# Two halves of 128 tokens per pair of weight tiles behind the delta rule, one expert's weights kept resident, and two norms joined

## The diff under test

From the output projection of the delta rule on, a pair of weight tiles is used twice: `half_columns` and `half_rows` first multiply tokens 0 to 127 with both tiles, then tokens 128 to 255 with both, and release each tile only after its second use. Squares, sums, square roots, reciprocals and the passes on VectorE run on one half at a time, and the sums of a half are issued between matmuls of the other half's product. ScalarE applies the channel gain of a norm while it reads the product's bank. Both `ple_w` products are issued between the group norm's steps. In the attention, the scores, softmax, transposes and values of the first 128 queries, and then of the second 128, are issued between the products of the last q tile and of the gates, four heads or two at a time. Dense products and the rest have four banks each. The output is stored by halves.

Ahead of that: expert 16's three tiles are loaded before the expert loop into SBUF outside the ring and stay there until it is computed; the ring carries the other 31. The lora tile's load is issued before the last expert's rows are stored. The source of the clearing store is a small tile. The final norm of the first block and the first norm of the second block take their sums in one pass: the second norm's variance is the sum of the squares with the final gain, times the square of the first norm's reciprocal root; the final norm's own output is written later.

The diff, cut to its core:

```diff
+        RESIDENT = 16
+        resident = work[:, work_size - 2 * SLOT:]
+        resident_down = work[:, 0:SLOT]
+        mo.update(carve([("yg", 4096), ("comb", 2048)], at=work_size - 2 * SLOT))
+        assert 6168 + 4608 + 2300 <= work_size - 2 * SLOT
+        resident_loaded = sem("resident_loaded")
...
             body(1, 1)
-            with eng.Fori(1, EXPERTS // 2) as i:
+            with eng.Fori(1, RESIDENT // 2) as i:
                 body(2 * i, 0)
                 body(2 * i + 1, 1)
+            body(RESIDENT, 0, stays=True)
+            with eng.Fori(RESIDENT // 2, EXPERTS // 2 - 1) as i:
+                body(2 * i + 1, 1, later=True)
+                body(2 * i + 2, 0, later=True)
+            body(EXPERTS - 1, 1, later=True)
 
...
-        def ple_tiles(l):
-            post_tile(f"ple_w{l}", (0, 2 * D, P, 2, a["ple_w_2"][l].rearrange("(c p) n -> p c n", p=P)))
-            square(f"ple_gate{l}_", a["ple_gate_2"][l], 2)
 
         post_tile("lora", (0, 512, P, DC, cols(a["a_w1_2"][0], 0, 64)), (512, 512, P, DC, cols(a["a_a1_2"][0], 0, 64)),
                   (1024, D, 64, 1, a["a_w2_2"][0].unsqueeze(1)), (2048, D, 64, 1, a["a_a2_2"][0].unsqueeze(1)))
         for i, name in enumerate("rkvg"):
             square(f"rwkv_{name}", a["a_w_in_2"][0, i], 2)
+        post_tile("ple_w", *[(2 * D * l, 2 * D, P, 2, a["ple_w_2"][l].rearrange("(c p) n -> p c n", p=P)) for l in range(2)])
         square("rwkv_out", a["a_w_out_2"][0], 2)
-        ple_tiles(0)
+        square("ple_gate0_", a["ple_gate_2"][0], 2)
         square("kv", a["kv_w_2"], 4)
         square("b_in", a["b_w_in_2"][0], 4)
         square("b_out", a["b_w_out_2"][0], 2)
-        ple_tiles(1)
+        square("ple_gate1_", a["ple_gate_2"][1], 2)
 
         C, NC = 64, T // 64
...
+            bank = banks.open(pe, "rms5")
+            before = sum(RMS_PARTS[:5])
+            for g, (buf, parts) in enumerate(((sq, (1, 2)), (conv, (3, 3)))):
+                for c in range(DC):
+                    if c in (0, DC // 2):
+                        pe.wait_ge(rms_squares, before + parts[c // (DC // 2)])
+                    last = pe.matmul(bank[:, g * T:(g + 1) * T], ones, buf[:, c, :], start=(c == 0), stop=(c == DC - 1))
...
+            def embed(l):
+
+                for i in range(4):
+                    bank = wide.open(pe, f"pe{l}_{i}")
+                    for j in range(2):
+                        f = 2 * i + j
+                        for c in range(2):
+                            last = pe.matmul(bank[:, j * T:(j + 1) * T], ple_w[:, l, c, f * P:(f + 1) * P], pt[:, l, c, :], start=(c == 0), stop=(c == 1))
+                    last.then_inc(*wide.filled())
...
+            embed(0)
             pe.wait_ge(*X.at("centred_sq"))
-            bank = banks.open(pe, "gvar")
+            bank = side.open(pe, "gvar")
...
+            embed(1)
+            release_tile()
+            for t in range(TT):
+                pe.wait_ge(*W.at(f"gn_rstd{t}"))
+                for i in range(2):
+                    bank = side.open(pe, f"gb{t}{i}")
+                    for f in range(4):
+                        at = 2 * (t * DC + 4 * i + f)
+                        last = pe.matmul(bank[:, f * P:(f + 1) * P], tmp[0][:, 64 * at:64 * at + P], ident, start=True, stop=True)
+                    last.then_inc(*side.filled())
...
+            def half_columns(name, h, j, rhs, out, aside=None, later=None):
+
+                w = slot(slot_of[name] if h else use_tile(name))
+                bank = wide.open(pe, f"{out}{h}{j}")
+                for f in range(4):
+                    for c in range(DC):
+                        last = pe.matmul(bank[:, f * P:(f + 1) * P], w[:, c, f * P:(f + 1) * P], rhs[:, c, HALVES[h]], start=(c == 0), stop=(c == DC - 1))
+                    if f == 3:
+                        last.then_inc(*wide.filled())
+                    if f == 1 and aside:
+                        aside()
+                    if f == 2 and later:
+                        later()
+                if h:
+                    release_tile()
+
+            def half_rows(name, h, j, rows, out, aside=None):
+
+                w = slot(slot_of[name] if h else use_tile(name))
+                bank = wide.open(pe, f"{out}{h}{j}")
+                for c in range(DC):
+                    last = pe.matmul(bank[:, :], rows[:, c, HALVES[h]], w[:, c, :], start=(c == 0), stop=(c == DC - 1))
+                    if c == 3 and aside:
+                        aside()
+                last.then_inc(*wide.filled())
+                if h:
+                    release_tile()
+
+            def sums(k, h):
+
+                pe.wait_ge(*Z.at(f"sq{k}_{h}"))
+                bank = side.open(pe, f"rms{k}_{h}")
+                for c in range(DC):
+                    last = pe.matmul(bank[:, 0:P], ones, z_sq[:, c, HALVES[h]], start=(c == 0), stop=(c == DC - 1))
+                last.then_inc(*side.filled())
+
+            def rotate(name, src, evac, h):
+
+                for i in range(2):
+                    pe.wait_ge(*wide.emptied(f"{evac}{h}{i}"))
+                    bank = side.open(pe, f"{name}{h}{i}")
+                    pe.matmul(bank[:, :], con("rot"), src[:, 4 * i:4 * i + 4, HALVES[h]], start=True, stop=True).then_inc(*side.filled())
+
...
-            pe.wait_ge(*W.at("y"))
-            project_all("rwkv_out", chunks(w_["lw"], 8), "ro")
-            pe_rms(7, [[chunks(tmp[1], 8)[:, c, :] for c in range(DC)]])
...
-            ple(0, W.at("attn_in"))
-            pe_rms(9, [[chunks(sq4, 8)[:, c, :] for c in range(DC)]])
-            pe.wait_ge(*Y.at("hkv"))
-            hkv, hq = chunks(z["hkv"], 8), chunks(z["hq"], 8)
-            project_all("kv", hkv, "kk")
...
+            pe.wait_ge(*W.at("y0"))
+            half_columns("rwkv_out0", 0, 0, y8, "ro")
+            half_columns("rwkv_out1", 0, 1, y8, "ro")
+            pe.wait_ge(*W.at("y1"))
+            half_columns("rwkv_out0", 1, 0, y8, "ro", lambda: sums(7, 0))
+            half_columns("rwkv_out1", 1, 1, y8, "ro")
+            pe.wait_ge(*W.at("x1_0"))
+            half_columns("ple_gate0_0", 0, 0, xv, "pg0_", lambda: sums(7, 1))
+            half_columns("ple_gate0_1", 0, 1, xv, "pg0_")
+            pe.wait_ge(*W.at("x1_1"))
+            half_columns("ple_gate0_0", 1, 0, xv, "pg0_", lambda: sums(8, 0))
+            half_columns("ple_gate0_1", 1, 1, xv, "pg0_", None, lambda: sums(9, 0))
+            pe.wait_ge(*Y.at("hkv_0"))
+            half_columns("kv0", 0, 0, hkv, "kk", lambda: sums(8, 1))
+            half_columns("kv1", 0, 1, hkv, "kk", None, lambda: sums(9, 1))
+            pe.wait_ge(*Y.at("hkv_1"))
+            half_columns("kv0", 1, 0, hkv, "kk")
+            half_columns("kv1", 1, 1, hkv, "kk")
+            half_rows("kv2", 0, 0, hkv, "vv", lambda: rotate("kr", kt, "kk", 0))
+            half_rows("kv3", 0, 1, hkv, "vv")
+            half_rows("kv2", 1, 0, hkv, "vv", lambda: rotate("kr", kt, "kk", 1))
+            half_rows("kv3", 1, 1, hkv, "vv")
+            pe.wait_ge(*Y.at("hq_0"))
+            half_columns("b_in0", 0, 0, hq, "qq")
+            half_columns("b_in1", 0, 1, hq, "qq")
+            pe.wait_ge(*Y.at("hq_1"))
+            half_columns("b_in0", 1, 0, hq, "qq", lambda: rotate("qr", qt, "qq", 0))
+
+            first, second = HALVES
...
-            for hh in range(8):
-                diff_scores(hh)
-                if hh in (2, 4, 6):
-                    gate(hh // 2)
-                if hh >= 2:
-                    diff_turn(hh - 2)
-            diff_turn(6)
-            diff_turn(7)
-            for h2 in range(4):
...
+
+            def middle_of_gates():
+                turn_first(1)
+                scores_second(2)
+                scores_second(3)
+                values_first(0)
+                values_first(1)
+
+            def last_of_gates():
+                head_sums(0)
+                turn_second(0)
+                turn_second(1)
+                head_scales(0)
+
+            half_columns("b_in1", 1, 1, hq, "qq", scores_of_first_half)
+            half_columns("b_in2", 0, 0, hq, "gg", lambda: rotate("qr", qt, "qq", 1))
+            half_columns("b_in3", 0, 1, hq, "gg", scores_of_second_half)
+            half_columns("b_in2", 1, 0, hq, "gg", middle_of_gates)
+            half_columns("b_in3", 1, 1, hq, "gg", last_of_gates)
+            turn_second(2)
+            turn_second(3)
+            values_second(0)
+            pe.wait_ge(*Y.at("ot_0"))
+            half_columns("b_out0", 0, 0, ot, "bo", lambda: values_second(1))
+            half_columns("b_out1", 0, 1, ot, "bo", lambda: head_sums(1), lambda: head_scales(1))
+            pe.wait_ge(*Y.at("ot_1"))
+            half_columns("b_out0", 1, 0, ot, "bo", lambda: sums(10, 0))
+            half_columns("b_out1", 1, 1, ot, "bo")
+            pe.wait_ge(*Y.at("x4_0"))
+            half_columns("ple_gate1_0", 0, 0, xv, "pg1_", lambda: sums(10, 1))
+            half_columns("ple_gate1_1", 0, 1, xv, "pg1_")
```

(171 more changed lines are left out.)

618 lines of the change are left out of this document (328 added, 290 removed), and 1 row of the table mo.

## The computation

```python
# first block, end
ys  = (silu(xb @ w_gate[e]) * (xb @ w_up[e])) @ w_down[e]        # for each of 32 experts, top 2 per token
x   = rms_norm(x + g_f * combine(ys), final_norm_g)

# second block, layers i = 0, 1
xn = rms_norm(h, norm_pre[i])
# i = 0: delta rule over 256 tokens, then a group norm per head of 64
y  = (group_norm(delta(...)) * lnx_g + lnx_b + bonus) * silu(g) @ a_w_out      # 1024 x 1024
# i = 1: attention with two softmax maps per head, 8 heads, queries in blocks of 128
kv = rms_norm(h, kv_norm) @ kv_w                                  # 1024 x 2048, k gets a partial rotation
qg = xn @ b_w_in                                                  # 1024 x 2048, q gets it too
o  = (softmax(s1) - lam * softmax(s2)) @ v                        # causal
y  = (rms_norm_per_head(o) * (1 - lam_init) * silu(gate)) @ b_w_out
# both
h = h + rms_norm(y, norm_post[i])
h = h + rms_norm(sigmoid(h @ ple_gate[i]) * (p[i] @ ple_w[i]), ple_norm[i])
```

## The kernel as it stood

| | us |
|---|---|
| median of 3 runs (lowest, highest) | 1453.52 (1451.19, 1457.12) |
| profiled execution: its own time, its span | 1450.96, 1448.8 |
| busy: TensorE matmul, VectorE, ScalarE | 1173.2, 427.1, 231.1 |
| expert loop, first matmul to last | 264.20 to 766.05 |
| final norm and first norm of the second block, first square to last gain | 789.23 to 813.92 |
| group means' matmuls begin, output projection begins | 1064.58, 1086.47 |
| output projection ends, first ple_gate begins (7.07 us of ple_w product in it) | 1116.54, 1130.06 |
| first ple_gate ends, kv product begins | 1158.45, 1189.80 |
| b_in tiles 0 and 1 end, b_out begins | 1281.72, 1355.67 |
| b_out ends, second ple_gate begins (7.07 us of ple_w product in it) | 1384.03, 1397.54 |
| second ple_gate ends, end of the span | 1425.93, 1448.8 |

### Its profile

How to read it: one execution, slowest core, us unless ns; L and a number is a source line. 1 busy time by engine, 2 the same in 40 slices (tenths; PEclk the granted TensorE clock), 3 DMA queues, 4 the chain that set the end, 5 groups by cost and what they waited for, 6 DMA issues and landing times. The chain is left out here.

```text
span 1448.8 us, 17188 instructions
## 1 busy us (share of the span) xinstructions
PE 1173.2 (81%) x7198; PEld 755.9 (52%) x7198; DVE 427.1 (29%) x917; ACT 231.1 (16%) x421; POOL 41.9 (3%) x45
## 2 busy tenths in 40 slices
PE   5999675678878777878783599999779949998895
PEld 2786565222222222222222387689778837576874
DVE  1347424210110001010102623865550240246122
ACT  2041212000000000000001210423111110026121
POOL 0000000100000000000001100000000000000000
PEclk9999786799999999999996799999889969999897
DMA  9946814499999999999995044310013313332110
GB/s 368 330 152 216 312 58 166 194 420 428 426 427 426 428 428 427 427 427 427 426 386 178 33 147 143 116 59 3 3 45 106 126 58 116 116 117 87 55 62 29
DMA packets 75706, 322.44 MB, mean 223 GB/s; under 512 B 9216, under 2 KB 10240, under 8 KB 63104
## 3 DMA queue, kind: packets, MB, share of 16 engines
q1 hardware_dynamic: 72512, 311.10, 54.3%
q0 software_dynamic: 3136, 10.49, 1.9%
HBM read 309.25 MB, written 12.32 MB: 222 GB/s over the span
## 5 line engine op out<-in xcount | busy, mean ns | idle before, releaser
L454 PE MATMUL bank<-work,ring 128*128 128x256 f32 x1536 | 346.8, 387 | 21.6 <-DVE work L1871 5.8
L454 PEld LDWEIGHTS bank<-work,ring 128*128 128x128 f32 x1536 | 296.4, 194 | 71.2 <-issue 12.7
L643 PE MATMUL bank<-ring,work 128*64 128x512 f32 x1024 | 251.3, 643 | 38.7 <-DMA ring<-in_w_up 25.2
L643 PEld LDWEIGHTS bank<-ring,work 128*64 128x64 f32 x1024 | 77.7, 141 | 190.4 <-issue 168.4
L657 PE MATMUL bank<-ring,work 128*64 128x512 f32 x512 | 116.9, 598 | 16.5 <-DVE work L1614 16.5
L1611 DVE TENSOR_TENSOR work<-bank,work 128x256 f32<-128x256 f32 x32 | 13.6, 425 | 316.1 <-ACT work L1118 316.1
L657 PEld LDWEIGHTS bank<-ring,work 128*64 128x64 f32 x512 | 33.9, 136 | 78.9 <-issue 54.8
L273 DVE RECIPROCAL rst<-root 128x256 f32<-128x256 f32 (+1 forms) x12 | 22.6, 1886 | 131.2 <-ACTq L284 131.2
L454 PE MATMUL bank<-xt,ring 128*128 128x256 f32 x256 | 56.3, 380 | 2.7 <-DVE xt L1836 2.2
L1618 DVE COPY work<-bank 128x512 f32<-128x512 f32 x32 | 22.1, 692 | 121.6 <-PE bank L657 121.6
L729 PE MATMUL bank<-ring,work 128*128 128x512 f32 x128 | 55.8, 594 | 0.8 <-issue 0.8
(11 more groups left out here) (392 smaller groups left out, 1161.8 us busy)
## 6 DMA issues: line engine op xcount, KB each, us to landing
ring<-in_w_gate SPq DMA_DIRECT2D x32, 2048.0 KB, 17.7
ring<-in_w_up SPq DMA_DIRECT2D x32, 2048.0 KB, 22.1
ring<-in_w_down SPq DMA_DIRECT2D x32, 2048.0 KB, 22.6
ring<-in_ada_w SPq DMA_DIRECT2D x12, 2048.0 KB, 12.2
ring<-in_a_w_in SPq DMA_DIRECT2D x8, 2048.0 KB, 8.0
ring<-in_w_in SPq DMA_DIRECT2D x5, 2048.0 KB, 17.1
yrow_scratch<-work SPq DMA_DIRECT2D x64, 128.0 KB, 21.7
ring<-in_ple_gate SPq DMA_DIRECT2D x4, 2048.0 KB, 7.9
```

The lines of the kernel that those rows point to most:

```text
L454: last = pe.matmul(bank[:, j * T:(j + 1) * T], w[:, c, fs[i + j] * P:(fs[i + j] + 1) * P], rhs[:, c, :], start=(c == 0), stop=(c == nc_ - 1))
L643: last = pe.matmul(psum[2 + p_][64 * half:64 * half + 64, :], x_c, gate_up[:, c, half], start=(c == 0), stop=(c == DC - 1))
```

## Measured

Run time went down by 5.5%.

| | us |
|---|---|
| before, median of 4 runs (lowest, highest) | 1455.32 (1451.19, 1457.32) |
| after, median of 4 runs (lowest, highest) | 1374.37 (1374.22, 1376.76) |
| ratio after to before, 95% interval | 0.9451 (0.9425 to 0.9477) |
| forecast | 1370, range 1350 to 1398 |

A forecast was written before the change was run, and what follows sets the result against it. Bounds: the weight stream in the expert loop, the joined norms ahead, and TensorE's order with norm gaps behind the delta rule. Gains of 101 us less 7 for double weight loads and 11 for shorter instructions gave -83: 1370 us, range 1350 to 1398.

The forecast's parts named there:

- The expert loop bound by its weight stream: Expert loop from about expert 4: stream at 427 GB/s, 14.7 us per expert; loading expert 16 ahead ends it about 12.5 sooner.
- The joined norms: Final norm of first block with first of second: one pass of squares, sums and gains goes, 24.7 to about 16, -8.5.
- The ple_w products in the group norm's waits: Ahead of the output projection: both ple_w products (14 us) move into the group norm's waits, putting it 3.5 us later.
- The gap behind the output projection: After the output projection: the gap of 13.5 us, with 7 of ple_w in it, closes, -13.5.
- the 31 us ahead of the kv product: From ple_gate's end to kv: half 0's two norms run behind half 1's products; about 5 of 31 us stay, -26.
- Attention: From b_in1's end to b_out, with 28 us of gate products: some 54 instead of 74 us, -20.
- the gap ahead of the last ple_gate: Between b_out and the last ple_gate product: the gap closes, -13.5 us.
- The end: Behind the last product: 23 us become 12.5, -10.5.
- The second weight loads: Products by halves load weights twice: 896 instructions at 0.224 for 0.216 us cost 7 us.
- 11 us for more instructions and sqrt tables: Estimated cost of more, shorter ScalarE and VectorE instructions, sqrt tables alternating with sigmoid, and halves not ready in time.
- the 18 us charged against them: Costs set against the gains: 7 us for weights loaded twice and 11 for shorter instructions, sqrt tables and late halves.
- The strongest way to slower: 128-column products at 0.18 us each, from falling clock or weight loads: 896 pairs cost 130 us, ending near 1485; slower 0.03.

The follow-up runs named there:

- run 32: Not a follow-up run: the words say TensorE had run 32 instructions with two moving columns each, in 3.6 us, before the second ple_w product.

## Afterwards

### Why the prediction was nearly right, and which of its terms were not

The forecast was 1370 us in a range of 1350 to 1398; measured were 1374.4 us, 0.9451 (0.9425 to 0.9477) of the time before.

**The main cause** is that norms and softmax now run behind dense products. With the same instructions, but the sums over squares of the first 128 tokens issued behind both products instead of between the second half's matmuls, the kernel took 1408.3 us, 34 more. With the attention's matmuls issued behind the gate products it took 1402.7, 28 more. Added up that is 62 of the 81 us. The weights of one expert kept resident are worth 14 (1388.3 us without, with the lora tile's load back in its old place too), the joined norms 5.5 (1379.9 without). With all four put back, but still working in halves, the kernel took 1451.0 us, 0.9982 (0.9968 to 0.9996) of the time before. So the four together are 76.6 us where one by one they add up to 81.7, and what is left (halves, shorter passes, gains on ScalarE, moved ple_w products) gives next to nothing in sum; whether parts of it cancel was not measured. The halves are needed all the same: they make the independent work that the order can use.

**The expert loop bound by its weight stream: -12.5 forecast, -12.1 measured with the wait behind it.** In the loop alone it is 10.0. The mechanism was right, the price of an expert was not: it counted 6.3 MB of weights as 14.7 us, but each expert also gathers and stores rows, and from expert 19 to expert 31 (counted from 0) the loop before went at (752.24 - 560.87)/12 = 15.95 us each, which at 427 GB/s are 6.8 MB. With one expert resident it went at (741.89 - 559.33)/12 = 15.2 us there; the stream still ran at 419 to 427 GB/s from 560 to 750 us, so it was using up its lead. About 3 us were lost while the resident expert was computed and freed no slot of the ring (378 and 411 instead of 427 GB/s for 40 us), and the last expert took 15.8 us where it had taken 13.8, with a granted clock of 0.90 for 1.00.

**The joined norms: -8.5 forecast, -4.8 measured** (19.9 us for 24.7 from the first square to the last gain). The step that failed is the size of the joined sums. They are twice the matmuls in one piece, behind a wait of 3.79 us, and took 9.33 us at a granted clock of 0.76, 0.29 us for an instruction that takes 0.22 at full clock. The two separate sums before took 11.1 us, so joining them saved 1.8 and not half.

**The ple_w products in the group norm's waits: +3.5 forecast, +5.1 measured.** The second of them took 8.84 us where 7.07 were counted, since the granted clock was 0.73 and 0.84 in it. TensorE had not been idle before it: it had run 32 instructions with two moving columns each, in 3.6 us. Four of the other five kernels show the same 8.84 us. The one with all four changes put back shows 7.15 us at a clock of 1.00 behind the same instructions, so what they were is not enough to tell when the clock falls.

**The gap behind the output projection, and the 31 us ahead of the kv product: -13.5 and -26 forecast, together -39.5; measured -32.2** over three stages, -12.3, -23.3 and +3.4 in the kv product's, where the second half's sums and wait now stand. The mechanism was right: of the 31 us TensorE had been idle for 19, and two waits of 1.9 us are left, better than the 5 us forecast. What was wrong is the size: the other 12 us were sums over squares, which are work of TensorE. They did not go away but moved among the products, six blocks of 1.8 us for both gaps. Moved work counts as saved only where TensorE was idle, or where it ran at a slow clock.

**Attention and the gap ahead of the last ple_gate: -20 and -13.5 forecast, -22.6 and -5.4 measured.** This step was wrong in its second half. The forecast closed the gap and forgot what moves into it: for the second half the values of four heads, sums and scales of all eight, and the first half's sums of the norm behind, 7.1 us of TensorE, now stand between b_out's matmuls. Together the two are -28.0 for -33.5.

**The end: -10.5 forecast, -6.2 measured.** The wait behind the last product fell as forecast, from 22.9 to 12.3 us. But two blocks of sums of 1.95 us each and the dearer halves moved in front of it.

**The second weight loads: +7 forecast, +6.8 measured.** At full clock one instruction of 128 columns follows the other after 14.29/128 = 0.1116 us, two of them 0.223; one of 256 columns after 6.90/32 = 0.2156. So 896 instructions of 256 columns, each now two of 128, cost 896 x 0.0076 = 6.8 us by these rows. This term was right.

**11 us for more instructions and sqrt tables: the size came out, the reason did not.** It was an estimate without a row. Behind the output projection's begin the forecast terms are -83.5 in all, and -65.5 with the 18 us charged against them; the stages there, which hold those costs already, come to -66.4. So 83.5 - 66.4 - 6.8 = 10.3 us stand where 11 were charged. Table loads behind the delta rule rose from 15 to 22, yet most stand where TensorE does not wait. What the rows show in their place is TensorE's own moved work: six blocks of sums of 1.8 us ahead of the kv product's end, 7.1 us among b_out's matmuls, 3.6 behind, some 21 us; by the difference, shorter waits and a faster clock gave about half of it back. That the total came out 4 us off is luck in this term.

**The strongest way to slower**, products of 128 columns at 0.18 us, did not happen. In the stretch before from which that pace was taken the granted clock was 0.50, half clock; in the new order it is 1.00 from 1107 us, the first ple_gate product, up to the last 45 us, and 0.96 there. (By the prediction's own terms that way adds up to -101 + 11 + 130 = +40 us, some 1494 and not 1485.) But its second cause, the weight loads, is near: instructions with a new load of 128x128 and only one or two moving columns follow each other after 0.112 us too, as those with 128 do, and those with a load of 128x64 after 0.03. The Trainium skill, "TensorE: Matmul & The Clock Gate", section "LDWEIGHTS (loading the stationary operand)", puts a load at the number of columns divided by 1.2, in ns; an estimate from it is 107 ns for 128 columns, and the trace's 112 is close to it. So by these rows the halves are as narrow as pays here: an instruction with fewer columns would take the same time.

What stays open: what the ple_w products in the group norm's waits are worth alone, and the gains on ScalarE, as no kernel put only them back.

### What to carry to other kernels

Where a norm stands between two products, split the tokens in two and put the first half's sums, root and gains behind the second half's product; here some 62 of 81 us came from the order and next to none from the split without it. Count moved TensorE work in every stage where it lands: closing a gap of 13.5 us gave 5.4 where 7.1 us of other matmuls moved in. A wait can cost more than its length: behind one of 5.12 us a block of sums ran at half clock and took 3.78 us for 1.95.

### What the hardware showed beyond what was expected

- In f32 an instruction with a new 128x128 weight load follows the one before after 0.216 us with 256 moving columns and after 0.112 with 128, and also with two or one. Halving from 256 to 128 columns costs 3 to 4%; by these rows, going further would gain no time per instruction. The rows (start, length, instructions) are of the kernel with all four changes put back, then of the changed one:

```profile
1072.62 7.07 PE L931 MATMUL bank<-work,ring 128*128 128x256 f32 x32
1079.52 3.63 PE L944 MATMUL bank<-cst,ring 128*128 128x2 f32 x32
1083.01 7.15 PE L931 MATMUL bank<-work,ring 128*128 128x256 f32 x32
```

```profile
1303.26 1.84 PE L1109 MATMUL bank<-cst,ring 128*128 128x1 f32 x16
1304.97 2.03 PE L975 MATMUL bank<-work,ring 128*128 128x128 f32 x16
```

- Taking the products from in front of the attention cost 28 us where 20 were expected; in that stretch the mean granted clock fell from 1.00 to 0.74, and a block of sixteen 256-column instructions behind a wait of 9.38 us took 3.78 us at a clock of 0.50 (1.2 GHz), as many between products 2.00.
- The granted clock can fall without an idle wait that the profile shows. Behind the group variance's 32 instructions of two moving columns, which the profile shows as 3.30 us busy in 3.30, it was 0.73, and the ple_w product there took 8.84 us instead of 7.07:

```profile
1060.00:1063.30 3.30, 3.30 (x33) 3.30 (x31) 0.41 (x2) 1.88 (x2) 0.00 (x0) 1.00 0.00 0
1063.30:1066.00 2.70, 2.70 (x11) 2.31 (x11) 1.65 (x3) 0.34 (x2) 0.00 (x0) 0.73 0.00 0
```

(Windows of the changed kernel: stretch, length; busy us and instructions of TensorE's matmuls, its weight loads, VectorE, ScalarE and GpSimd; granted clock, DMA share, GB/s.) In the kernel with all four changes put back the same instructions were followed by a clock of 1.00 and 7.15 us, so the fall does not come each time; what decides it stays open.

- A switch of ScalarE's function table costs 1.30 us from one activation's end to the next one's start where nothing else is waited for, here and at 1150.12 us, in the timeline of ScalarE after the change:

```profile
1361.97 1.26 ACT L1414 ACTIVATE work<-work,prm 128x128 f32<-128x128 f32 x4
1363.24 1.28 ACT L1390 ACT_TABLE_LOAD   x1
1364.54 0.37 ACT L1390 ACTIVATE root<-bank,cst 128x128 f32<-128x128 f32 x1
```

The Trainium skill, "ScalarE: Activation LUTs", section "What ACT_TABLE_LOAD costs", gives 1283 ns for the load, with which the trace agrees (1.28 us), and 1380 ns of drain on top of it, 2.66 us for a switch; here no such drain is seen, and the measurement decides.
